# Small steps of the row norms and the root over channels moved to GpSimd, in a two-layer decoder step on eight cores

## The chip, the cores and the metric

One Trainium2 chip, all eight cores. Each core computes one prompt of 2048 tokens and 16 sampled tokens with the full weights; the cores don't talk to each other. The metric is the device time of the slowest core, in microseconds. The kernel before takes 1767.83 us, median of 3 runs (1767.78 to 1768.92).

## The reference, cut to what matters

```python
def _layer_norm(x, g, b):
    mu = jnp.mean(xf, axis=-1, keepdims=True); xc = xf - mu
    var = jnp.mean(xc * xc, axis=-1, keepdims=True)
    return xc * lax.rsqrt(var + LN_EPS) * g + b
def _odd_mixer(x, cache, w_in, conv_w, conv_b, ln_g, ln_b, w_out):
    z = x @ w_in
    g = z[..., :D_C] * jax.nn.sigmoid(z[..., D_C:])
    h, new_cache = _causal_dwconv(g, cache, conv_w, conv_b)      # 31 taps
    return jax.nn.silu(_layer_norm(h, ln_g, ln_b)) @ w_out, new_cache
def _conv_ffn(x, cache, w_gate, w_up, conv_w, conv_b, w_down):
    gate, new_cache = _causal_dwconv(x @ w_gate, cache, conv_w, conv_b)   # 3 taps
    return (jax.nn.silu(gate) * (x @ w_up)) @ w_down, new_cache
for l in range(2):            # layer 0: even mixer (S5 and spatial gating), layer 1: odd mixer
    x = _layer_norm(ALPHA * x + mixer(x), ln_mix_g[l], ln_mix_b[l])
    x = _layer_norm(ALPHA * x + _conv_ffn(x), ln_ffn_g[l], ln_ffn_b[l])
```

The model width is 1024, the ConvFFN's 2816. There are two kinds of norm in the changed parts: the four residual norms, over the 1024 values of a token, and the odd mixer's norm of the convolution's output, also over 1024 values, but held with channels on partitions.

## The kernel before, in words

The sequence is worked in two halves ("st" 0 and 1 in the code), of 1024 tokens each; the 16 sampled tokens ride with the second. Both halves of the even mixer's inside come first (0 to 290 us), then for each half: even mixer's output projection, ConvFFN 0, odd mixer, ConvFFN 1. Every engine has its program written out by hand in order; semaphores carry the dependences, and `SHARED` says which events share one. There is no planner.

**A projection with its row norm** (`pe_project`, `act_project`, `dve_project`, lines 830 to 886) goes by row blocks of 128 tokens: 8 in the first half, 8 and one of 16 tokens in the second. For a block TensorE makes two banks of 512 columns. VectorE adds the residual to each half (line 795, which also gives the sum of the half), ScalarE squares each half (783, with the sum of squares). Then, on VectorE, four steps on one column: mean (801), mean of squares (805), negative variance (807), minus epsilon (810). ScalarE takes the root (777), VectorE the reciprocal (816), then subtracts the mean and multiplies by the gain row (820, "gain" below) and multiplies by the reciprocal root and adds the bias row (823, "bias" below). VectorE's order is skewed: the residuals of block i, then reciprocal, gain and bias of block i−1, then the four small steps of block i. ScalarE's is: squares and root of block i, cast of block i−1 to bf16 (766), evacuation of block i−2 once turned (771). TensorE turns block i−2 (755, eight 128x128 matmuls) behind block i. The last two blocks are turned inside the stage that follows, behind its second and fourth item (`pe_late`, `act_late`).

Banks: 8, two a row block, free once the squares are taken. So TensorE can run some blocks ahead, but the turn of block i−2 ties it to the norms.

**The ConvFFN** (`pe_ffn`, 946) takes units of 256 columns; a unit's weights (`w_gu`, 1 MB as stored on chip) sit in one of three slots that all weight blocks share in a ring (`pool_w`, 914). An item is one 128-column block of one tile of tokens: eight matmuls for the gate (957), eight for the up projection (962). Tiles have 512 columns in the first half and 384, 384, 272 in the second. The first two units are interleaved, so unit 1 is wanted at the third item. GpSimd issues the loads, in order, each once its slot is free (`pool_ffn`, 937): unit 0's slot is free early, unit 1's and 2's when the projection's two weight blocks have been used for the last row block.

**The odd mixer** (`pe_odd`, `act_odd`, `dve_odd`) ends in a norm over channels. Sums come from TensorE (700, 702), variance and epsilon from VectorE (`dve_var`), the reciprocal root from ScalarE as Ln (732) and Exp (734), then VectorE centres each of the eight channel blocks (738) and multiplies each by the root (744, "scaling" below), and ScalarE applies Silu (1218). The first tile is done before the projection; the later ones three, three and two channel blocks at a time between its row blocks (`later_tiles`).

**Gain and bias rows** of the next norm (1 MB, `lngb`) are loaded by SyncE (`sp_gain`, 1097) into one buffer, GBT, after the last norm that uses it; only the first norm has a buffer of its own. At the change of halves SyncE also stores each row block of the output and loads the next half's residual rows (`sp_half_change`, 1113).

## Time and profile before

| | |
|---|---|
| runs | 1767.83 us (median of 3) |
| profiled execution | 1767.07 us |
| its span, core 3, the slowest | 1765.5 us (others 1743.8 to 1762.4) |
| TensorE matmul busy | 1537.5 us, 87% |
| VectorE | 1035.2 us, 59% |
| ScalarE | 873.6 us, 49% |
| GpSimd | 94.3 us, 5% |
| chain that ended last | TensorE 64%, VectorE 12%, DMA 8%, ScalarE 6% |

A busy share is an average over stages with different limits. A timeline row is the start, the time of one or of several merged instructions, engine, line, operation, what is written from what, shape and count; in brackets stands the idle time before it and what ended it. "arena" is all on-chip memory, "bank" any accumulation bank. DVE is VectorE, ACT ScalarE, PE TensorE, PEld its weight loads, POOL GpSimd, SP SyncE. The granted clock is the share of TensorE's full speed that the throttle gave in a stretch.

### The profile page before, as it was taken

What the parts mean: (1) busy time and instruction counts of PE and PEld (TensorE: products, weight loads), DVE (VectorE), ACT (ScalarE), POOL (GpSimd) and SP (SyncE); (2) the same over time, 40 slices, a digit from 0 to 9 for tenths busy, and PEclk for the clock granted to TensorE, in tenths of its full rate; (3) what the DMA queues carried; (4) which work ended last, traced back from release to release, by engine and by line L of the source; (5) the groups of instructions that cost most, each with busy time, mean ns of one, the idle gap of its engine ahead of it and who ended that gap; (6) DMA issues with size and microseconds to landing.
All of it is one profiled execution on the core that took longest, in us unless ns stands there. A gap on an engine that the chain in (4) does not pass through costs nothing.

```text
span 1765.5 us, 30619 instructions; the slowest of 8 cores (1743.8 to 1765.5 us)
## 1 busy us (share of the span) xinstructions
PE 1537.5 (87%) x9341; PEld 807.4 (46%) x9341; DVE 1035.2 (59%) x2100; ACT 873.6 (49%) x2145; POOL 94.3 (5%) x188
## 2 busy tenths in 40 slices
PE   4769777899999886699999789999898866899997
PEld 2435454344444432244444346665445422566643
DVE  7846775766644224866644677774433467667644
ACT  2555246755523235765531366663242368666521
POOL 2300010000000000000000000000000000000000
PEclk9979878999999987899999899999998978999999
DMA  9430125477810672076743347679127720577271
GB/s 159 74 55 1 38 52 150 84 120 117 123 25 1 141 170 55 10 148 111 133 116 108 114 87 119 115 127 27 7 69 175 153 68 1 113 130 122 36 45 61
DMA packets 57703, 157.09 MB, mean 89 GB/s; under 512 B 23355, under 2 KB 23611, under 8 KB 47977
## 3 DMA queue, kind: packets, MB, share of 16 engines
q0 software_dynamic: 17888, 93.89, 33.1%
q1 hardware_dynamic: 39657, 61.26, 15.6%
q8 instruction: 80, 1.31, 0.3%
q14 instruction: 78, 0.64, 0.1%
HBM read 231.43 MB, written 18.07 MB: 141 GB/s over the span
## 4 chain that ended last, share of the span: by engine, by line
PE 64%; DVE 12%; DMA 8%; issue 7%; ACT 6%; SPq 3%; DVEq 0%; POOL 0%; ACTq 0%; POOLq 0%
PE bank L957 17%; PE bank L962 16%; PE bank L983 16%; DMA arena<-gsd 3%; PE bank L1189 3%; PE bank L1163 2%; DVE arena L820 2%; PE bank L910 2%; PE bank L1168 2%; DMA gsd<-arena 1%; SPq L1084 1%; DMA cfs<-arena 1%; PE bank L1683 1%; DVE arena L795 1%; DMA arena<-c 1%
## 5 line engine op out<-in xcount | busy, mean ns | idle before, releaser
L957 PE MATMUL bank<-arena 128*128 128x512 bf16 (+2 forms) x1760 | 344.3, 339 | 8.8 <-DVE arena L1052 5.0
L962 PE MATMUL bank<-arena 128*128 128x512 bf16 (+2 forms) x1760 | 343.3, 338 | 0.8 <-DVE arena L1052 0.8
L983 PE MATMUL bank<-arena 128*128 128x512 bf16 (+1 forms) x1496 | 327.4, 380 | 0.0
L1060 DVE SCALAR_TENSOR_TENSOR arena<-arena 128x512 f32<-128x512 f32 (+2 forms) x220 | 141.8, 645 | 180.8 <-ACT arena L1023 179.4
L957 PEld LDWEIGHTS bank<-arena 128*128 128x128 bf16 x1760 | 171.2, 98 | 143.0 <-issue 10.5
L962 PEld LDWEIGHTS bank<-arena 128*128 128x128 bf16 x1760 | 172.2, 98 | 136.5 <-issue 2.2
L983 PEld LDWEIGHTS bank<-arena 128*128 128x128 bf16 (+1 forms) x1496 | 145.4, 98 | 174.3 <-issue 1.8
L1018 ACT COPY arena<-bank 128x512 f32<-128x512 f32 (+2 forms) x220 | 110.4, 502 | 217.8 <-PE bank L957 215.9
L795 DVE SCALAR_TENSOR_TENSOR arena<-arena,bank 128x512 f32<-128x512 f32 (+1 forms) x136 | 91.0, 685 | 176.0 <-PE bank L983 165.7
L783 ACT ACTIVATE bank<-arena 128x512 f32<-128x512 f32 (+1 forms) x136 | 81.3, 598 | 159.6 <-DVE arena L816 106.0
L1023 ACT ACTIVATE arena<-bank,arena 128x512 f32<-128x512 f32 (+2 forms) x220 | 155.0, 705 | 0.0
L1069 DVE SCALAR_TENSOR_TENSOR arena<-arena 128x512 f32<-128x512 f32 (+2 forms) x220 | 141.4, 643 | 18.8 <-issue 0.4
L910 PE MATMUL bank<-arena 128*128 128x512 bf16 (+1 forms) x544 | 137.6, 406 | 9.2 <-ACT arena L1218 8.0
L1052 DVE TENSOR_TENSOR arena<-arena,bank 128x512 bf16<-128x512 f32 (+2 forms) x220 | 126.8, 576 | 13.2 <-ACT arena L1002 13.0
L1002 ACT ACTIVATE arena<-arena 128x512 f32<-128x512 f32 (+2 forms) x220 | 122.7, 558 | 5.3 <-DVE arena L1069 5.2
L1189 PE MATMUL bank<-arena 128*32 128x512 bf16 x1024 | 73.2, 444 | 32.5 <-DMA arena<-gsd 29.8
L755 PE MATMUL bank<-arena 128*128 128x128 bf16 (+1 forms) x408 | 36.3, 221 | 70.2 <-ACT arena L766 65.4
L823 DVE SCALAR_TENSOR_TENSOR arena<-arena 128x1024 f32<-128x1024 f32 (+1 forms) x68 | 87.3, 1283 | 13.1 <-DVE arena L820 13.1
L910 PEld LDWEIGHTS bank<-arena 128*128 128x128 bf16 (+1 forms) x544 | 54.6, 102 | 82.3 <-issue 31.5
L820 DVE SCALAR_TENSOR_TENSOR arena<-arena 128x1024 f32<-128x1024 f32 (+1 forms) x68 | 86.0, 1265 | 4.5 <-DMA arena<-lngb 4.5
L1314 DVE TENSOR_TENSOR arena<-bank,arena 128x512 bf16<-128x512 f32 (+2 forms) x40 | 23.1, 582 | 107.7 <-ACT arena L1237 107.7
L777 ACT ACTIVATE arena<-arena 128x1 f32<-128x1 f32 (+1 forms) x68 | 13.8, 203 | 140.4 <-DVE arena L810 140.2
(254 smaller groups left out, 1730.4 us busy)
## 6 DMA issues: line engine op xcount, KB each, us to landing
arena<-w_gu POOLq DMA_DIRECT2D x44, 1024.0 KB, 10.5
...
arena<-lngb SPq DMA_DIRECT2D x8, 1024.0 KB, 7.5
...
arena<-w_inc POOLq DMA_DIRECT2D x8, 1024.0 KB, 11.0
...
```

Of the source, the lines that this page charges most:

```text
L820: dve.scalar_tensor_tensor(x, x, bn[:n, 12:13], gbt[:n, 0, :], ALU.subtract, ALU.mult).then_inc(*S.rgain(tag))
L910: ins = pe.matmul(bk, src[:, k, c:c + n], wv[:, k, :], start=k == 0, stop=k == 7)
L957: ins = pe.matmul(gb[:, :n], sv[:, k, j * 128:(j + 1) * 128], XB[:, k, c0:c0 + n], start=k == 0, stop=k == 7)
L962: ins = pe.matmul(ub[:, :n], sv[:, k, 256 + j * 128:256 + (j + 1) * 128], XB[:, k, c0:c0 + n], start=k == 0, stop=k == 7)
L983: ins = pe.matmul(bk, HID[:, k, c:c + n], WDN[:, k, h * 512:(h + 1) * 512], start=k == 0, stop=k == NH - 1)
L1002: act.activation(SG[r % 2][:, :n], AA[r % 2][:, :n], AF.Silu).then_inc(*S.silu(st, l, r))
L1018: act.copy(g[:, 2:2 + p], gb[:, :p]).then_inc(*S.gate_raw(st, l, r))
L1023: act.activation(aa[:, :n], gb[:, :n], AF.Identity, bias=colP(fcb + hj), scale=colP(fcw + 2 * NH + hj)).then_inc(*S.gate_lin(st, l, hj, ti))
L1052: dve.tensor_tensor(HID[:, hj, c0:c0 + n], SG[r % 2][:, :n], bank(("u", st, l, hj, ti))[:, :n], ALU.mult).then_inc(*S.hid(st, l, hj, ti))
L1060: dve.scalar_tensor_tensor(aa[:, :p], g[:, 1:1 + p], colP(fcw + NH + hj), aa[:, :p], ALU.mult, ALU.add).then_inc(*S.tap1(st, l, r))
L1069: dve.scalar_tensor_tensor(aa[:, :p], g[:, 0:p], colP(fcw + hj), aa[:, :p], ALU.mult, ALU.add).then_inc(*S.tap0(st, l, r))
L1189: ins = pe.matmul(bk[32 * q:32 * q + 32, :], lw[:, q * 8 + tg, :], gs[:, q, c0 + 4 * tg:c0 + 4 * tg + 512], start=tg == 0, stop=tg == 7, t ...
```

## The change

The four small steps, the root and the reciprocal of every row norm become six dependent operations on GpSimd: the two sums, the mean, its square, the difference, maximum and epsilon, and a power with exponent −0.5. VectorE keeps residual, gain and bias, and waits for the mean ahead of gain and for the power ahead of bias. The odd mixer's reciprocal root over channels becomes one power on GpSimd for each tile, in place of Ln and Exp. GpSimd's program is reordered, so that its weight loads stand between row norms: in a mixer's projection unit 0's load, then (in the odd mixer) the powers over channels, the norms of all row blocks but the last, unit 1's load, the last block's norm, then the ConvFFN's other loads. The gain rows of the second half's first norm get a buffer that lies over the ConvFFN's Silu and sampled-token buffers, and are loaded once the first half's last hidden block has been made; for that, two Silu of the second half's first ConvFFN wait for the last bias of the norm.

```diff
--- before.py
+++ after.py
@@ -82,15 +82,15 @@
     "pe_setup": ("bmm", "km"),
     "vnorm": ("v_bn", "v_mv", "v_eps", "v_rstd", "v_off", "v_norm", "v_g", "vn", "gbias0", "gbias", "gtok0", "gtok"),
     "s5_vec": ("md", "wad", "scan", "dm", "fs1", "fs2", "fs"),
...
+    "pool_ops": ("half", "ln_rs", "rsums", "rmean", "rmv", "rpos", "reps", "rrs", "p_first", "zl", "pc"),
     "pe_sample": ("rowsum", "usm", "s0t", "xss", "yss", "yts", "zms", "sntm", "gtok_tr", "fst_tr", "swap"),
     "act_sample": ("us", "s0b", "ye_s", "gl_s", "gbf_s", "sg_s", "snt", "gss", "fst"),
     "vec_sample": ("sns0", "tq", "sns", "ya_s"),
     "ln_vec": ("rb", "ln_m2", "ln_var", "ln_eps", "ln_sub", "hat"),
-    "ln_act": ("sq", "ln_log", "ln_rs"),
+    "ln_act": ("sq",),
     "ln_pe": ("st_m", "st_e"),
-    "row_vec": ("res", "rmean", "rmsq", "rmv", "reps", "rrs", "rgain", "aff"),
-    "row_act": ("rsq", "rsd", "xbt", "xb"),
+    "row_vec": ("res", "rgain", "aff"),
+    "row_act": ("rsq", "xbt", "xb"),
     "row_pe": ("proj", "xtr"),
 }
 SHARED_BY = {event: sem for sem, events in SHARED.items() for event in events}
@@ -479,11 +479,15 @@
     HID = F_.take([128, NH, NCOL], BF16)
     GRR = [F_.take([128, 2 + 512]) for _ in range(3)]
     AA = [F_.take([128, 512]) for _ in range(2)]
+    SG_W = F_.w
     SG = [F_.take([128, 512]) for _ in range(2)]
     CF = F_.take([128, NH, NS * 2])
     NEWG = F_.take([128, NH, NS])
+    CFP_W = F_.w
     CFP = F_.take([128, NH, 2])
     WDN = F_.take([128, NH, 1024], BF16)
+    GBT1 = view(SG_W, [128, 2, 1024])
+    assert SG_W + 2048 <= CFP_W
 
 
     XROWS = [view(STG_W + 6144 + 1024 * i, [128, 1024]) for i in range(8)]
@@ -726,12 +730,10 @@
         dve.wait_ge(*S.ln_var[tag])
         dve.tensor_scalar(m2, m2, 0.0, LN_EPS, ALU.max, ALU.add).then_inc(*S.ln_eps(tag))
 
-    def act_rs(act, tag, n):
+    def pool_rs(pool, tag, n):
         m2, rs = ln_bufs(tag, n)
-        act.wait_ge(*S.ln_eps[tag])
-        act.activation(m2, m2, AF.Ln).then_inc(*S.ln_log(tag))
-        act.wait_ge(*S.ln_log[tag])
-        act.activation(rs, m2, AF.Exp, scale=-0.5).then_inc(*S.ln_rs(tag))
+        pool.wait_ge(*S.ln_eps[tag])
+        pool.tensor_tensor(rs, m2, SGN[:, 4:5].to_broadcast([128, n]), ALU.pow).then_inc(*S.ln_rs(tag))
 
     def dve_centre(dve, tag, n, k, x):
 
@@ -771,11 +773,6 @@
             act.copy(XB[:, 4 * h:4 * h + 4, c:c + n], bank(("xtr", tag, h))[:, 0:4 * n].rearrange("p (a b) -> p a b", a=4)
                      ).then_inc(*S.xb(tag, h))
 
-    def act_root(act, tag, i, n):
-        bn = RBN[i % 2]
-        act.wait_ge(*S.reps[tag])
-        act.activation(bn[:n, 15:16], bn[:n, 14:15], AF.Sqrt, scale=-1.0).then_inc(*S.rsd(tag))
-
     def act_row_sq(act, tag, i, n):
         bn = RBN[i % 2]
         for h in range(2):
@@ -783,44 +780,51 @@
             act.activation(bank(("p", tag, h))[:n, :], X32R[i][:n, 512 * h:512 * h + 512], AF.Square, scale=1.0 / 32.0,
                            accum_out=bn[:n, 2 + h:3 + h]).then_inc(*S.rsq(tag, h))
 
-    def dve_row_stats(dve, tag, i, n, src, wait_x):
+    def gain_of(tag):
+        return GBT0 if tag[:3] == (0, "mix", 0) else GBT1 if tag[:3] == (1, "mix", 0) else GBT
+
+    def dve_row_res(dve, tag, i, n, h, src, wait_x):
         bn = RBN[i % 2]
         x = X32R[i]
-        if i >= 2:
-            dve.wait_ge(*S.aff[tag[:3] + (i - 2,)])
-        wait_x(i)
-        for h in range(2):
-            f = slice(512 * h, 512 * h + 512)
-            dve.wait_ge(*S.proj[tag, h])
-            dve.scalar_tensor_tensor(x[:n, f], src(i)[:n, f], ALPHA, bank(("p", tag, h))[:n, :], ALU.mult, ALU.add,
-                                     accum_out=bn[:n, h:h + 1]).then_inc(*S.res(tag, h))
-
-    def dve_row_var(dve, tag, i, n):
+        f = slice(512 * h, 512 * h + 512)
+        if h == 0:
+            if i >= 2:
+                dve.wait_ge(*S.aff[tag[:3] + (i - 2,)])
+            wait_x(i)
+        dve.wait_ge(*S.proj[tag, h])
+        dve.scalar_tensor_tensor(x[:n, f], src(i)[:n, f], ALPHA, bank(("p", tag, h))[:n, :], ALU.mult, ALU.add,
+                                 accum_out=bn[:n, h:h + 1]).then_inc(*S.res(tag, h))
+
+    def pool_row(pool, tag, i, n):
         bn = RBN[i % 2]
-        dve.wait_ge(*S.res[tag, 1])
-        dve.tensor_scalar(bn[:n, 12:13], bn[:n, 0:1], bn[:n, 1:2], 1.0 / 1024.0, ALU.add, ALU.mult
-                          ).then_inc(*S.rmean(tag))
-        dve.wait_ge(*S.rmean[tag])
-        dve.wait_ge(*S.rsq[tag, 1])
-        dve.tensor_scalar(bn[:n, 4:5], bn[:n, 2:3], bn[:n, 3:4], None, ALU.add).then_inc(*S.rmsq(tag))
-        dve.wait_ge(*S.rmsq[tag])
-        dve.scalar_tensor_tensor(bn[:n, 13:14], bn[:n, 12:13], bn[:n, 12:13], bn[:n, 4:5], ALU.mult, ALU.subtract
-                                 ).then_inc(*S.rmv(tag))
-        dve.wait_ge(*S.rmv[tag])
-        dve.tensor_scalar(bn[:n, 14:15], bn[:n, 13:14], 0.0, LN_EPS, ALU.min, ALU.subtract).then_inc(*S.reps(tag))
-
-    def dve_row_norm(dve, tag, i, n):
+        pool.wait_ge(*S.rsq[tag, 1])
+        pool.tensor_tensor(bn[:n, 4:6], bn[:n, 0:3:2], bn[:n, 1:4:2], ALU.add).then_inc(*S.rsums(tag))
+        pool.wait_ge(*S.rsums[tag])
+        pool.tensor_scalar(bn[:n, 12:13], bn[:n, 4:5], 1.0 / 1024.0, None, ALU.mult).then_inc(*S.rmean(tag))
+        pool.wait_ge(*S.rmean[tag])
+        pool.tensor_tensor(bn[:n, 13:14], bn[:n, 12:13], bn[:n, 12:13], ALU.mult).then_inc(*S.rmv(tag))
+        pool.wait_ge(*S.rmv[tag])
+        pool.tensor_tensor(bn[:n, 6:7], bn[:n, 5:6], bn[:n, 13:14], ALU.subtract).then_inc(*S.rpos(tag))
+        pool.wait_ge(*S.rpos[tag])
+        pool.tensor_scalar(bn[:n, 14:15], bn[:n, 6:7], 0.0, LN_EPS, ALU.max, ALU.add).then_inc(*S.reps(tag))
+        pool.wait_ge(*S.reps[tag])
+        pool.tensor_tensor(bn[:n, 16:17], bn[:n, 14:15], SGN[:n, 4:5], ALU.pow).then_inc(*S.rrs(tag))
+
+    def dve_row_gain(dve, tag, i, n):
         bn = RBN[i % 2]
         x = X32R[i][:n, :]
-        dve.wait_ge(*S.rsd[tag])
-        dve.reciprocal(bn[:n, 16:17], bn[:n, 15:16]).then_inc(*S.rrs(tag))
         if i == 0:
             dve.wait_ge(*S.gbt[tag[:3]])
-        gbt = GBT0 if tag[:3] == (0, "mix", 0) else GBT
-        dve.scalar_tensor_tensor(x, x, bn[:n, 12:13], gbt[:n, 0, :], ALU.subtract, ALU.mult).then_inc(*S.rgain(tag))
+        dve.wait_ge(*S.rmean[tag])
+        dve.scalar_tensor_tensor(x, x, bn[:n, 12:13], gain_of(tag)[:n, 0, :], ALU.subtract, ALU.mult
+                                 ).then_inc(*S.rgain(tag))
+
+    def dve_row_bias(dve, tag, i, n):
+        bn = RBN[i % 2]
+        x = X32R[i][:n, :]
         dve.wait_ge(*S.rgain[tag])
         dve.wait_ge(*S.rrs[tag])
-        dve.scalar_tensor_tensor(x, x, bn[:n, 16:17], gbt[:n, 1, :], ALU.mult, ALU.add).then_inc(*S.aff(tag))
+        dve.scalar_tensor_tensor(x, x, bn[:n, 16:17], gain_of(tag)[:n, 1, :], ALU.mult, ALU.add).then_inc(*S.aff(tag))
 
 
 
@@ -864,13 +868,15 @@
         for tag, i, c, n in tags:
             if between:
                 between(i)
-            dve_row_stats(dve, tag, i, n, src, wait_x)
+            for h in range(2):
+                dve_row_res(dve, tag, i, n, h, src, wait_x)
             if i >= 1:
                 t2, i2, _, n2 = tags[i - 1]
-                dve_row_norm(dve, t2, i2, n2)
-            dve_row_var(dve, tag, i, n)
+                dve_row_gain(dve, t2, i2, n2)
+                dve_row_bias(dve, t2, i2, n2)
         tag, i, c, n = tags[-1]
-        dve_row_norm(dve, tag, i, n)
+        dve_row_gain(dve, tag, i, n)
+        dve_row_bias(dve, tag, i, n)
 
     def act_project(act, st, which, l, before=None):
         tags = row_tags(st, which, l)
@@ -879,7 +885,6 @@
             if before:
                 before(i)
             act_row_sq(act, tag, i, n)
-            act_root(act, tag, i, n)
             if turned and i >= 1:
                 t2, i2, c2, n2 = tags[i - 1]
                 act_cast(act, t2, i2, n2)
@@ -934,14 +939,31 @@
         pool.dma_start(out=WDN[:, 2 * b:2 * b + 2, :].rearrange("p a b -> p (a b)"), in_=D["w_dn"][l, b]
                        ).then_inc(*S["wdn%d" % b].dma(st, l))
 
+    def pool_gu(pool, st, l, un):
+        pool_w(pool, ("gu", st, l, un), D["w_gu"][l, un], ("up_mm", (st, l, un * 2 + 1, tiles_of(st)[-1][2])))
+
+    def pool_mix_rows(pool, st, l):
+        tags = row_tags(st, "mix", l)
+        pool_gu(pool, st, l, 0)
+        if l == 1:
+            for tag, c0, n, ti in stage_tiles(st, "c", 1):
+                pool_rs(pool, tag, n)
+        for tag, i, c, n in tags[:-1]:
+            pool_row(pool, tag, i, n)
+        pool_gu(pool, st, l, 1)
+        tag, i, c, n = tags[-1]
+        pool_row(pool, tag, i, n)
+
     def pool_ffn(pool, st, l):
-        lt = tiles_of(st)[-1][2]
-        for un in range(11):
-            pool_w(pool, ("gu", st, l, un), D["w_gu"][l, un], ("up_mm", (st, l, un * 2 + 1, lt)))
-            if un >= 2:
-                pool_down(pool, st, l, un - 2)
+        for un in range(2, 11):
+            pool_gu(pool, st, l, un)
+            pool_down(pool, st, l, un - 2)
         for b in range(9, 11):
             pool_down(pool, st, l, b)
+
+    def pool_ffn_rows(pool, st, l):
+        for tag, i, c, n in row_tags(st, "ffn", l):
+            pool_row(pool, tag, i, n)
 
     def pe_ffn(pe, st, l):
         for r, (hj, c0, n, ti) in enumerate(ffn_items(st)):
@@ -999,6 +1021,8 @@
             if r >= 2:
                 h2, _, _, t2 = items[r - 2]
                 act.wait_ge(*S.hid[st, l, h2, t2])
+            if (st, l) == (1, 0) and r < 2:
+                act.wait_ge(*S.aff[(1, "mix", 0, ROW_LAST[1])])
             act.activation(SG[r % 2][:, :n], AA[r % 2][:, :n], AF.Silu).then_inc(*S.silu(st, l, r))
 
         for r, (hj, c0, n, ti) in enumerate(items):
@@ -1098,8 +1122,7 @@
 
         if before:
             sp.wait_ge(*S.aff[before + (ROW_LAST[before[0]],)])
-        gbt = GBT0 if ln == (0, "mix", 0) else GBT
-        sp.dma_start(out=gbt.rearrange("p a b -> p (a b)"), in_=D["lngb"][LN_ROW[ln[1:]]]).then_inc(*S.gbt.dma(ln))
+        sp.dma_start(out=gain_of(ln).rearrange("p a b -> p (a b)"), in_=D["lngb"][LN_ROW[ln[1:]]]).then_inc(*S.gbt.dma(ln))
 
     def sp_load_x(sp, st, i):
         src, rows, c = x_rows(st)[i]
@@ -1114,10 +1137,11 @@
         sp_load_x(sp, 1, 8)
         sp.wait_ge(*S.up_mm[0, 1, NH - 1, LT0])
         sp.dma_start(out=XB, in_=YMD).then_inc(*S.ym_in.dma(0))
+        sp.wait_ge(*S.hid[0, 1, NH - 1, LT0])
+        sp.wait_ge(*S.gbt[0, "ffn", 1])
+        sp_gain(sp, (1, "mix", 0), None)
         for i in range(8):
             sp_store_y(sp, 0, i)
-            if i == 7:
-                sp_gain(sp, (1, "mix", 0), (0, "ffn", 1))
             if i:
                 sp.wait_ge(*S["ystored%d" % (i - 1)][0])
                 sp_load_x(sp, 1, i - 1)
@@ -1139,10 +1163,11 @@
 
     CCC_DST = lambda q: (lambda k0, nk: CC[:, k0:k0 + nk, q * 120:(q + 1) * 120])
 
-    def pool_odd(pool, st):
+    def pool_inc(pool, st, un):
         lt = tiles_of(st)[-1][2]
-        for un in range(4):
-            pool_w(pool, ("inc", st, un), D["w_inc"][un], ("glu_b", (st, un * 2 + 1, lt)))
+        pool_w(pool, ("inc", st, un), D["w_inc"][un], ("glu_b", (st, un * 2 + 1, lt)))
+
+    def pool_outc(pool, st):
         for blk in range(2):
             pool_w(pool, (("outc", st), blk), D["w_oc"][blk], ("proj", ((st, "mix", 1, ROW_LAST[st]), blk)))
 
@@ -1263,7 +1288,6 @@
                 if gi == 2:
                     act_c_sq(act, st, cs[i])
         tl = stage_tiles(st, "c", 1)
-        act_rs(act, tl[0][0], tl[0][2])
         for step in cs[len(PASSES[2]):]:
             act_c_sq(act, st, step)
         if st == 1:
@@ -1271,9 +1295,6 @@
             act.wait_ge(*S.trs[("ccs",), 0, 1])
         for k in range(8):
             act_hb(act, tl[0][0], tl[0][2], k)
-        for tag, c0, n, ti in tl[1:]:
-            act_rs(act, tag, n)
-
         def later_tiles(i):
             for tag, c0, n, ti in tl[1:]:
                 if c0 // 128 - 3 <= i < c0 // 128:
@@ -2531,14 +2552,22 @@
         pool.wait_ge(*S.ident0[0])
         pool.affine_select(ident, ident, pattern=[[-1, 128]], compare_op=ALU.not_equal, fill=1.0, base=0,
                            channel_multiplier=1).then_inc(*S.ident(0))
+        pool.memset(SGN[:, 4:5], -0.5).then_inc(*S.half(0))
         pool.memset(halo_ffn, 0.0).then_inc(*S.zero_halo(0))
         pool_even(pool)
         for st in range(2):
-            if st:
-                pool_out(pool, st)
+            pool_mix_rows(pool, st, 0)
             pool_ffn(pool, st, 0)
-            pool_odd(pool, st)
+            for un in range(3):
+                pool_inc(pool, st, un)
+            pool_ffn_rows(pool, st, 0)
+            pool_inc(pool, st, 3)
+            pool_outc(pool, st)
+            pool_mix_rows(pool, st, 1)
             pool_ffn(pool, st, 1)
+            if st == 0:
+                pool_out(pool, 1)
+            pool_ffn_rows(pool, st, 1)
 
     def sp_program(sp):
         sp_even(sp)
```

## Rows read from the trace of the kernel before

**Rows 1.** Timeline of VectorE, even mixer's projection: start us, us, engine, line.

```profile
304.37 0.69 DVE L795 SCALAR_TENSOR_TENSOR arena<-arena,bank 128x512 f32<-128x512 f32 x1
...
305.59 0.16 DVE L816 RECIPROCAL arena<-arena 128x1 f32<-128x1 f32 x1
305.67 1.27 DVE L820 SCALAR_TENSOR_TENSOR arena<-arena 128x1024 f32<-128x1024 f32 x1
...
308.32 0.21 DVE L801 TENSOR_SCALAR arena<-arena 128x1 f32<-128x1 f32 x1
...
309.60 0.69 DVE L795 SCALAR_TENSOR_TENSOR arena<-arena,bank 128x512 f32<-128x512 f32 x1
```

**Rows 2.** Groups by line, ScalarE: busy us, mean ns | idle before us.

```profile
L777 ACT ACT_TABLE_LOAD x15 | 19.2, 1283 | 16.7 <-DVE arena L810 16.7
...
L1218 ACT ACT_TABLE_LOAD x11 | 14.1, 1283 | 5.3 <-DVE arena L744 5.1
```

**Rows 3.** Timeline of VectorE, odd mixer's projection, second half.

```profile
1453.79 1.28 DVE L823 SCALAR_TENSOR_TENSOR arena<-arena 128x1024 f32<-128x1024 f32 x1 [0.18 <-DVE arena L820]
...
1480.13 0.21 DVE L805 TENSOR_SCALAR arena<-arena 128x1 f32<-128x1 f32 x1 [1.68 <-ACT bank L783]
...
1504.89 1.28 DVE L823 SCALAR_TENSOR_TENSOR arena<-arena 128x1024 f32<-128x1024 f32 x1 [0.18 <-DVE arena L820]
```

**Rows 4.** The timelines of SyncE and VectorE at the change of halves.

```profile
988.27 0.38 SPq L1102 DMA_DIRECT2D arena<-lngb  x1
...
996.59 1.28 DVE L820 SCALAR_TENSOR_TENSOR arena<-arena 128x1024 f32<-128x1024 f32 x1 [4.47 <-DMA arena<-lngb]
```

**Rows 5.** The timeline of TensorE at the start of a ConvFFN.

```profile
332.70 1.89 PE L957 MATMUL bank<-arena 128*128 128x512 bf16 x8
...
340.16 1.89 PE L957 MATMUL bank<-arena 128*128 128x512 bf16 x8
...
349.84 1.89 PE L957 MATMUL bank<-arena 128*128 128x512 bf16 x8 [0.82 <-ACT arena L771]
```

**Rows 6.** Timelines of GpSimd and TensorE, second weight block.

```profile
329.79 0.53 POOL L919 DMA_DIRECT2D arena<-w_gu  x1 [51.01 <-PE bank L910]
...
1042.75 1.46 PE L957 MATMUL bank<-arena 128*128 128x384 bf16 x8 [2.03 <-DMA arena<-w_gu]
...
1516.83 2.72 PE L957 MATMUL bank<-arena 128*128 128x384 bf16 x8 [3.75 <-DVE arena L1052]
```

**Rows 7.** DMA issues between 329 and 331 us: KB each, us to landing.

```profile
arena<-w_gu POOLq DMA_DIRECT2D x1, 1024.0 KB, 10.2
```

**Rows 8.** The timelines of GpSimd and VectorE: GpSimd's small operations.

```profile
1.47 0.29 POOL L2532 TENSOR_SCALAR_AFFINE_SELECT arena<-arena 128x128 f32<-128x128 f32 x1 [0.21 <-POOL arena L2530]
...
63.11 1.89 POOL L1512 CAST arena<-arena 128x2048 bf16<-128x2048 f32 x1 [5.28 <-DVE arena L2252]
...
221.76 0.69 DVE L2368 TENSOR_TENSOR arena<-arena 128x512 bf16<-128x512 f32 x1 [0.24 <-DVE arena L2360]
221.87 0.64 POOL L1494 COPY arena<-arena 128x4 bf16<-128x4 bf16 x1
```

**Rows 9.** The timeline of ScalarE in the even mixer's projection.

```profile
330.98 1.14 ACT L766 CAST arena<-arena 128x512 bf16<-128x512 f32 x2
```

**Rows 10.** Timeline of VectorE, odd mixer's projection, first half.

```profile
710.08 1.28 DVE L823 SCALAR_TENSOR_TENSOR arena<-arena 128x1024 f32<-128x1024 f32 x1 [0.18 <-DVE arena L820]
...
749.41 1.28 DVE L823 SCALAR_TENSOR_TENSOR arena<-arena 128x1024 f32<-128x1024 f32 x1 [0.18 <-DVE arena L820]
```

**Rows 11.** Busy time by window: us, PE, PEld, DVE, ACT, POOL, granted clock.

```profile
1516.00:1518.00 2.00, 1.17 (x4) 0.58 (x5) 1.35 (x3) 1.85 (x7) 0.00 (x0) 0.61 0.88 332
```

**Rows 12.** The timeline of VectorE around the odd mixer's norm over channels.

```profile
685.06 4.86 DVE L738 TENSOR_TENSOR arena<-arena,bank 128x512 f32<-128x512 f32 x8
...
1438.79 0.36 DVE L727 TENSOR_SCALAR arena<-arena 128x384 f32<-128x384 f32 x1
...
1442.37 1.49 DVE L744 TENSOR_TENSOR arena<-arena 128x384 f32<-128x384 f32 x3
```

1 line of the change is left out of this document (removed).

## The prediction

> **What bounds the kernel now.** I read the page first (busy shares, then the chain that ended last), then the timeline of each engine through the four stages in which a mixer's output is projected row by row (even mixer at 292 to 340 us and 980 to 1040 us, odd mixer at 693 to 756 us and 1435 to 1511 us; first half, then second half of the sequence), then the waits and the DMA issues there. The chain is mostly TensorE inside the ConvFFN; there, and in the down projection (9.5 us of matmuls a row block), the row norms lie beside TensorE and are worth nothing. In the four mixer projections it is another engine that repeats.
>
> In the even mixer's, VectorE repeats every 5.23 us [rows 1]: residual half at 304.37, next row block's at 309.60. TensorE needs 16 matmuls of 0.216 us and a turn of 0.45, 3.9 us. Within 5.23 us, the small steps from 308.32 to the next residual take 1.28 and the reciprocal 0.08. In the odd mixer's, ScalarE reloads its table twice a row block, Sqrt and Silu in turn: 15 loads before the root, 11 before Silu, 1.28 us each [rows 2], and VectorE waits for the squares behind them (1.68 us in the row at 1480.13 [rows 3]). At the change of halves the first gain waits 4.47 us for its weights [rows 4], since they go into the buffer that the last norm still reads. Behind each projection the ConvFFN wants its second weight block almost as soon as it lands [rows 5 to 7].
>
> **The change part by part.** The profiled execution took 1767.07 us (span 1765.5), 0.8 under the median of 1767.83; I sum against it and call the offset 1.
>
> Row period. What is left to VectorE is two residual halves 1.22, gain 1.45, bias 1.20: 3.87 us, just under TensorE's 3.9. But bias now waits for six dependent operations on GpSimd. No row shows these. The nearest dependent pair there leaves 0.21 us between the end of one and the start of the next [rows 8], and a free copy takes 0.19, so 0.40 an operation; the ends are 0.32 (VectorE's spacing for such steps, from 308.32 on [rows 1]) and 0.8 (a GpSimd step that meets VectorE, 0.64 in [rows 8], with its gap). I take 0.45, near the free pair. The second thing is that collision: the copy at 221.87 took 0.64, not 0.19, and ended with the VectorE operation of two on-chip operands that had started at 221.76 [rows 8]. Gain and bias are such operations (x and the gain row), 1.28 us each [rows 1, 3]; a residual half reads a bank instead. Start the clock at a residual half of row block i+1. The squares of row block i end near 3.3 us of the period before (ScalarE casts at once, 1.1 [rows 9], turns 0.96, then squares 1.22), run into bias, and the first step is held to 0. Steps two and three end at 0.6 and 1.05, the fourth is caught by gain (1.22 to 2.49) and ends at 2.65, five and the power end near 3.6, bias runs 3.65 to 4.85. If the fourth slips in ahead of gain it is 4.4. I take 4.6 us; the ends are 3.9 (no hold, TensorE the bound) and 6.6 (0.8 an operation). The Trainium skill, "SBUF — State Buffer", Who interferes with whom, says that a VectorE instruction with two SBUF inputs and a GpSimd instruction that reads SBUF exclude each other for a whole instruction. The trace agrees (0.64 against 0.19); without that rule the period would be 3.9, and the sum some 11 us lower.
>
> Even mixer, first half. Up to row block 3, TensorE's fill allows 1.7 us; four further row blocks at 5.23 − 4.6 give 2.5: −4.2.
>
> Even mixer, second half. The gain weights now go to a buffer of their own, loaded a stage before, so the 4.47 us wait [rows 4] goes. Next late is the first row's mean, behind its squares: gain at 990.9 not 996.59, its bias (six steps, held by gain) ends at 994.8 not 999.3: −4.5. TensorE restarts from a shorter idle: another −1.3. Five row blocks × 0.63: −3.1. Together −8.9. The last norm of the stage before is longer on GpSimd, +0.3.
>
> Odd mixer, first half. Row block 0's small steps go (−1.65 with their wait for squares). Bias of block 0 starts at 710.08 and of block 6 at 749.41 [rows 10], 39.3 us. The next two keep centring and scaling beside them (three blocks at 0.61 twice, 3.6, then two, 2.4, over 3.87): 7.3 with their gaps and 6.1, where they took 8.6 and 7.4; then four at 4.6: 31.8. −7.5, with the start −9.2. ScalarE without loads needs 5.3 and is hidden.
>
> Odd mixer, second half. Bias 0 to bias 7 takes 1453.79 to 1504.89, 51.1 us [rows 3]. Without loads ScalarE needs 5.1 a block (three Silu, squares, cast, turn), so VectorE sets it: 3.87 plus centring and scaling (0.92 a pair at 384 columns, 0.70 at 272): 5.7, 6.0, 6.0, 5.3, then 3 × 4.6: 36.8. −14.3; block 0, no longer behind a load and the small steps, −3.3. Together −17.6.
>
> Against it: a moved load. The ConvFFN's second weight block (w_gu, unit 1) sits in GpSimd's order. Before, only its slot held it, free 2.9 us ahead of the ConvFFN's first matmul: issue 329.79, first matmul 332.70, landing 10.2 us after issue, wanted at 340.16 [rows 5 to 7]. So it has no slack now, and in the second half TensorE already waits 2.03 us for it [rows 6]. After, it stands behind the norm chain of the last row block but one. That chain ends 1.8 us after the first matmul of the ConvFFN (both follow from bias of the block before: matmul at +1.65, chain at +3.5), so it lands at +12.2 where +7.5 (halves of 512 columns) or +5.8 (384) is wanted. First half: item 4 began 17.1 us after the first matmul (349.84 − 332.70); after it is 12.2 + 6.9 of matmuls + 0.6 turn + 1.3 of ScalarE = 21.0, +3.9, twice. Second half: item 3 at 12.4 and 12.8, after 14.8: +2.4, +2.0. Then the clock. After TensorE's 3.75 us idle the eight matmuls at 1516.83 took 2.72 us instead of 1.46, granted clock 0.61, partly the level of 1.2 GHz [rows 6, 11]; some 1.9 us each time. Three stages get such an idle anew: +5.7. Together +18.0. Silu's table load after the projection goes in three stages, but it lies under this wait.
>
> The root over channels: one power of 512 columns twice, 384 four times in all with 272 (384, 384, 272), for Ln, Exp and loads. No row shows a power. Below, a pass at the rate of the free cast (128x2048 in 1.89 us [rows 8]) is 0.92 ns a column, 0.5 us for 512. Above, a logarithm, a product and an exponential of forty such passes are 37 ns, 19 us. I take twelve passes, 11 ns: 5.6 us for 512, 4.2 for 384, an estimate from that row, and the largest unknown. What hides it: the eight centrings, 4.86 us for 512 [rows 12], 3.7 for 384; for the later tile in the second half 1439.1 to 1442.37, 3.3 us [rows 12]; about 5 in the first. Over the cover: 0.7 + 0.5 + 0.9 + 0.6: +3. The Trainium skill, "GPSIMD Engine Reference", Elementwise — side-by-side cycle accounting, gives bodies of more than two operations a rate of about 3 operations per cycle; by it a power of 40 would be an estimated 11 ns a column as well, of 130 some 36. No run here shows it.
>
> All else at nothing: norms beside the down projection (9.5 us cover; if GpSimd needed more, that block would pay), the end of the program (four steps, a root and a reciprocal against six steps held by gain: within 0.3), Silu's new wait in the second half, which the cast ahead of it has already paid.
>
> Sum: −4.2 − 8.9 − 9.2 − 17.6 = −39.9; +18.0 + 3 + 0.3 = −18.6; 1767.07 − 18.6 = 1748.5, with the offset 1749 us.
>
> **Rivals.**
> (a) Slower: the power over channels is slow. Beyond the cover each ns a column costs 1.8 us up to the last tile, 2.1 with it; the gain is gone at some 22 ns (11 us for 512 columns), and at 37 ns it is 1800 us. For: no GpSimd row here does more than one simple step. Against: twelve passes fit.
> (b) The six steps are slow, 0.8 us each: period 6.6, sixteen row blocks × 2.0 = +32, 1781 us. It decides from a period of 5.8. For: holds of 0.64 [rows 8]. Against: the free ones of 0.19.
> (c) The moved load costs nothing: the chain of the last row but one ends early, or it lands faster than 10.2. 1731 us. Against: the order is strict.
> (d) The change doesn't do what it says about tables: loads stay in the odd mixer. ScalarE then remains its bound, +14, 1763 us. Against: Square runs under either table without a load, and only Sqrt and Ln take Silu's away.
>
> **How the numbers follow.** Forecast 0.58 (1738 to 1760), (a) 0.14, (b) 0.11, (c) 0.11, (d) 0.06. Some of (a) and (b) lies below their break-even points. The measurement tells 0.2%, 3.5 us. Faster 0.80, same 0.04, slower 0.16. The range reaches to the near part of (b) and takes in most of (c): 1728 to 1778.
>
> **What would show it.** Right: VectorE's period near 4.6 us in the even mixer; GpSimd steps of 0.2 us, and of over 1 us where gain or bias runs; no table load between the projection's rows; the first gain of the second half at once; TensorE waiting 5 to 6 us for w_gu after two ConvFFN items in four places, with a lower clock behind it. Wrong: a period over 5.2; a power of 512 columns over 11 us, with scaling waiting for it; no wait for w_gu; a table load before each root's successor.

## The result, and the profile after

The changed kernel takes 2048.30 us, median of four runs (2041.20 to 2187.83), against 1768.38 (1767.78 to 1769.46) beside it: 1.1565 times the time before, 95% interval 1.1534 to 1.1596. In the run of 2187.83 us the cores of one die showed a lower granted clock than the others (0.80 against 0.87), and it is left out of the ratio. Forecast were 1749 us and a range of 1728 to 1778. The page of the changed kernel: span, busy times, two of the 40-slice rows, and two groups by line (busy us, mean ns | idle before us and what ended it).

```profile
span 2039.7 us, 30582 instructions; the slowest of 8 cores (2024.4 to 2039.7 us)
PE 1541.2 (76%) x9341; PEld 809.8 (40%) x9341; DVE 983.8 (48%) x1760; ACT 819.3 (40%) x2036; POOL 601.8 (30%) x602
PE   5587788999998302189999889999975100799997
POOL 1200113001200698831002510012004899500012
PEclk9789779999998656599999999999988555899998
L736 POOL TENSOR_TENSOR arena<-arena 128x512 f32<-128x512 f32 (+2 forms) x5 | 330.7, 66142 | 85.8 <-DVE arena L731 85.8
L746 DVE TENSOR_TENSOR arena<-arena 128x512 f32<-128x512 f32 (+2 forms) x40 | 21.2, 588 | 266.5 <-POOL arena L736 191.1
```

The two holes in TensorE's row (slices 14 to 17 and 31 to 35) lie where GpSimd is at 4 to 9 tenths: the odd mixers. There L736, the power over channels, takes 330.7 us in five instructions, and VectorE's scaling (L746) waits for it. TensorE's own busy time hardly moved (1537.5 to 1541.2 us); VectorE's fell by 51 us (1035.2 to 983.8), as its small steps are gone. The granted clock in the holes falls to 0.5 and 0.6. The timeline of the changed kernel in the first half's odd mixer, GpSimd and VectorE (start us, us):

```profile
680.85 82.01 POOL L736 TENSOR_TENSOR arena<-arena 128x512 f32<-128x512 f32 x1 [32.69 <-DVE arena L731]
682.14 4.86 DVE L740 TENSOR_TENSOR arena<-arena,bank 128x512 f32<-128x512 f32 x8
763.03 4.90 DVE L746 TENSOR_TENSOR arena<-arena 128x512 f32<-128x512 f32 x8 [76.03 <-POOL arena L736]
770.87 81.92 POOL L736 TENSOR_TENSOR arena<-arena 128x512 f32<-128x512 f32 x1 [8.01 <-DVE arena L731]
```

One power of 512 columns takes 82 us. VectorE's eight centrings (L740), the cover that the forecast counted [rows 12], last 4.86. The groups of L736 by shape, changed kernel:

```profile
L736 POOL TENSOR_TENSOR arena<-arena 128x512 f32<-128x512 f32 x2 | 163.9, 81966 | 40.7 <-DVE arena L731 40.7
L736 POOL TENSOR_TENSOR arena<-arena 128x384 f32<-128x384 f32 x2 | 123.1, 61546 | 45.1 <-DVE arena L731 45.1
L736 POOL TENSOR_TENSOR arena<-arena 128x272 f32<-128x272 f32 x1 | 43.7, 43689 | 0.0
```

82.0, 61.5 and 43.7 us over 512, 384 and 272 columns are 160 ns a column each time. The rest of the change runs much as forecast. The timelines of GpSimd and VectorE in the even mixer, which answer to [rows 1]:

```profile
315.05 1.12 POOL L801 TENSOR_TENSOR arena<-arena 128x2 f32<-128x2 f32 x1 [1.36 <-ACT bank L780]
316.34 0.23 POOL L803 TENSOR_SCALAR arena<-arena 128x1 f32<-128x1 f32 x1 [0.16 <-POOL arena L801]
316.71 0.19 POOL L805 TENSOR_TENSOR arena<-arena 128x1 f32<-128x1 f32 x1
317.05 0.19 POOL L807 TENSOR_TENSOR arena<-arena 128x1 f32<-128x1 f32 x1
317.40 0.22 POOL L809 TENSOR_SCALAR arena<-arena 128x1 f32<-128x1 f32 x1 [0.16 <-POOL arena L807]
317.77 1.53 POOL L811 TENSOR_TENSOR arena<-arena 128x1 f32<-128x1 f32 x1
...
307.51 0.69 DVE L795 SCALAR_TENSOR_TENSOR arena<-arena,bank 128x512 f32<-128x512 f32 x1 [0.25 <-DVE arena L827]
...
310.19 1.29 DVE L827 SCALAR_TENSOR_TENSOR arena<-arena 128x1024 f32<-128x1024 f32 x1 [0.18 <-DVE arena L819]
311.73 0.69 DVE L795 SCALAR_TENSOR_TENSOR arena<-arena,bank 128x512 f32<-128x512 f32 x1 [0.25 <-DVE arena L827]
316.37 0.69 DVE L795 SCALAR_TENSOR_TENSOR arena<-arena,bank 128x512 f32<-128x512 f32 x1 [0.25 <-DVE arena L827]
317.59 1.28 DVE L819 SCALAR_TENSOR_TENSOR arena<-arena 128x1024 f32<-128x1024 f32 x1
319.41 1.29 DVE L827 SCALAR_TENSOR_TENSOR arena<-arena 128x1024 f32<-128x1024 f32 x1 [0.54 <-POOL arena L811]
```

Free steps are 0.34 to 0.37 us apart. The power of one column is 0.57 us when free (at 308.55), here 1.53, as it runs into the gain pass of 317.59, so bias waits 0.54. VectorE's period is 4.22 us (307.51 to 311.73), where it waits for no other engine, and 4.64 in the next (311.73 to 316.37).

### The profile page after: what moved, and what is told of

It reads as the page before. It is cut to its first block, busy times and chain, and to the rows that moved or that the text cites. A ratio compares the mean times of both kernels' runs of the same rounds, so it can differ in the third digit from the quotient of the medians.

```text
span 2039.7 us, 30582 instructions; the slowest of 8 cores (2024.4 to 2039.7 us)
## 1 busy us (share of the span) xinstructions
PE 1541.2 (76%) x9341; PEld 809.8 (40%) x9341; DVE 983.8 (48%) x1760; ACT 819.3 (40%) x2036; POOL 601.8 (30%) x602
## 4 chain that ended last, share of the span: by engine, by line
PE 58%; issue 12%; POOL 10%; DVE 8%; DMA 8%; ACT 3%; SPq 1%; DVEq 0%; POOLq 0%; ACTq 0%
PE bank L1005 16%; PE bank L979 15%; PE bank L984 15%; POOL arena L736 8%; DMA arena<-gsd 3%; PE bank L1214 2%; DMA arena<-w_gu 2%; PE bank L1188 2%; PE bank L1193 2%; PE bank L915 1%; DMA gsd<-arena 1%; DVE arena L827 1%; PE bank L1704 1%; DMA arena<-c 1%; PE bank L1654 1%
## 5 line engine op out<-in xcount | busy, mean ns | idle before, releaser
L979 PE MATMUL bank<-arena 128*128 128x512 bf16 (+2 forms) x1760 | 348.1, 341 | 19.6 <-DMA arena<-w_gu 17.4
L736 POOL TENSOR_TENSOR arena<-arena 128x512 f32<-128x512 f32 (+2 forms) x5 | 330.7, 66142 | 85.8 <-DVE arena L731 85.8
L984 PE MATMUL bank<-arena 128*128 128x512 bf16 (+2 forms) x1760 | 347.2, 341 | 0.0
L924 POOL DMA_DIRECT2D arena<-w_gu x44 | 24.4, 555 | 505.4 <-PE bank L984 427.2
L746 DVE TENSOR_TENSOR arena<-arena 128x512 f32<-128x512 f32 (+2 forms) x40 | 21.2, 588 | 266.5 <-POOL arena L736 191.1
L801 POOL TENSOR_TENSOR arena<-arena 128x2 f32<-128x2 f32 (+1 forms) x68 | 29.1, 429 | 355.4 <-ACT bank L780 355.3
L819 DVE SCALAR_TENSOR_TENSOR arena<-arena 128x1024 f32<-128x1024 f32 (+1 forms) x68 | 87.1, 1280 | 39.8 <-POOL arena L803 39.8
```

What stands on the lines that cost most here:

```text
L736: pool.tensor_tensor(rs, m2, SGN[:, 4:5].to_broadcast([128, n]), ALU.pow).then_inc(*S.ln_rs(tag))
L979: ins = pe.matmul(gb[:, :n], sv[:, k, j * 128:(j + 1) * 128], XB[:, k, c0:c0 + n], start=k == 0, stop=k == 7)
L984: ins = pe.matmul(ub[:, :n], sv[:, k, 256 + j * 128:256 + (j + 1) * 128], XB[:, k, c0:c0 + n], start=k == 0, stop=k == 7)
```

## The experiments

Ratios are to the kernel before, run on the same chip beside each kernel, with 95% intervals. Medians of that kernel were 1762 to 1766 us there. T in an expectation is the theory under test, R1 and R2 are its rivals. Four questions were open: whether the power is all of the loss, what sets its price, whether the rest of the change gains what was forecast, and by which part.

**1. The root over channels back on ScalarE (the rest as changed).**

```diff
-        pool.tensor_tensor(rs, m2, SGN[:, 4:5].to_broadcast([128, n]), ALU.pow).then_inc(*S.ln_rs(tag))
...
+        act.activation(m2, m2, AF.Ln).then_inc(*S.ln_log(tag))
+        act.wait_ge(*S.ln_log[tag])
+        act.activation(rs, m2, AF.Exp, scale=-0.5).then_inc(*S.ln_rs(tag))
```

> The changed kernel with one part undone: the root over channels of the odd mixer is again a logarithm and an exponential on ScalarE; the small steps of the row norms, the third gain buffer and the early weight load stay as changed. Theory T (all of the loss is the power over channels, 160 ns per column in the changed kernel's trace, 330.7 us over five tiles, of which by the forecast's formula (1792e - 16.9) + (272e - 5.65) with e = 0.160 some 305 us end up on the path): 2045 - 305 + 2 for the logarithm and exponential that come back, 1738 to 1750 us. Rival R1 (the power is hidden in part and the small steps of the norms or the late weight load lose time of their own): above 1770 us. Rival R2 (the power cost more than its own length, since TensorE came back at its lower clock after each stop): below 1735 us.

Measured 1736.29 us, 0.9831 (0.9794 to 0.9868). Without the power the change gains 27 us. That is 2 us below T's range of 1738 to 1750; by the ratio it is 1738 beside the 1768 of the first chip, at its lower end. R1 is out. R2's "below 1735" lies inside the interval, so a few us of price beyond the power's own length are not excluded.

**2. The same place, a multiply in place of the power** (the kernel leaves the root out).

```diff
-        pool.tensor_tensor(rs, m2, SGN[:, 4:5].to_broadcast([128, n]), ALU.pow).then_inc(*S.ln_rs(tag))
+        pool.tensor_tensor(rs, m2, SGN[:, 4:5].to_broadcast([128, n]), ALU.mult).then_inc(*S.ln_rs(tag))
```

> The changed kernel with one word changed: the operation over channels on GpSimd multiplies by the constant instead of raising to its power, with the same operands, shapes, waits and place (so the root itself is left out). Theory T (the price is that of the power operation): a multiply of 512 columns lies by GpSimd's rows (a cast of 2048 columns 3.08 us, 1.5 ns per column) near 0.8 to 1.5 us, so the kernel runs within 8 us of the one with the root back on ScalarE, 1735 to 1755 us. Rival R1 (any operation of GpSimd on two 32-bit operands, one of them a repeated column, is slow, or GpSimd is held up by VectorE's use of the memory port during the centring): the operation still takes tens of us and the time stays over 1800 us.

Measured 1736.74 us, 0.9842 (0.9811 to 0.9873). Groups by shape of this kernel:

```profile
L736 POOL TENSOR_TENSOR arena<-arena 128x512 f32<-128x512 f32 x2 | 2.1, 1058 | 45.6 <-DVE arena L731 45.6
L736 POOL TENSOR_TENSOR arena<-arena 128x384 f32<-128x384 f32 x2 | 1.6, 824 | 47.9 <-DVE arena L731 47.9
```

Place, operands, waits and GpSimd's queue cost next to nothing: the kernel lies 0.5 us beside experiment 1's, and one word makes 82 us out of 1.06. Against the changed kernel the time differs by 312 us between the medians and 305 between the ratios (the changed kernel ran on another chip). So R1 is out.

**3. The power on half the columns, and on half the partitions** (the other half is multiplied, its root left out).

```diff
...
+        pool.tensor_tensor(rs[:, :h], m2[:, :h], SGN[:, 4:5].to_broadcast([128, h]), ALU.pow)
+        pool.tensor_tensor(rs[:, h:], m2[:, h:], SGN[:, 4:5].to_broadcast([128, n - h]), ALU.mult
+                           ).then_inc(*S.ln_rs(tag))
```
```diff
...
+        pool.tensor_tensor(rs[64:], m2[64:], c[64:], ALU.mult).then_inc(*S.ln_h(tag))
+        pool.wait_ge(*S.ln_h[tag])
+        pool.tensor_tensor(rs[:64], m2[:64], c[:64], ALU.pow).then_inc(*S.ln_rs(tag))
...
```

> The changed kernel, where the power over channels is taken of the first half of each tile's columns and the rest is multiplied by the constant (that half of the root is left out). Theory T (the price is 160 ns for each column of a power, and all of it is on the path, as the whole takes 311 us of a sum of 330.7): 2048 less 165, 1875 to 1890 us. Rival R1 (a power has a large fixed price, paid once for each instruction however many columns, and the three widths seen so far only look linear): above 1920 us.

> The changed kernel, where the power over channels is taken of all columns but on 64 partitions alone, and the other 64 are multiplied by the constant (their root is left out). Theory T (the price goes by columns, all partitions being worked on side by side): 82 us for 512 columns again, 2040 to 2055 us. Rival R1 (the price goes by elements): 41 us for 512 columns, 1875 to 1890 us.

Half the columns: 1881.22 us, 1.0673 (1.0642 to 1.0704). Half the partitions: 2045.92 us, 1.1619 (1.1582 to 1.1655). Groups by shape, first kernel, then second:

```profile
L737 POOL TENSOR_TENSOR arena<-arena 128x256 f32<-128x256 f32 x2 | 82.3, 41165 | 41.0 <-DVE arena L731 41.0
L737 POOL TENSOR_TENSOR arena<-arena 128x136 f32<-128x136 f32 x1 | 22.0, 22027 | 0.0
```
```profile
L739 POOL TENSOR_TENSOR arena<-arena 64x512 f32<-64x512 f32 x2 | 163.9, 81940 | 0.3
```

41.2 us for 256 columns and 22.0 for 136, but 81.9 for 512 columns on 64 partitions. The price goes by the column and has next to no fixed part (41.165 − 256 × 0.1593 = 0.4 us); fewer partitions save nothing. The two kernels ran on one chip and lie 164.7 us apart, for 165.4 us of power left out (half of 330.7): beyond the cover, all of it is on the path. Theory T held in both.

**4. The power alone, in the kernel before** (`pool_rs` behind the first w_gu block, `act_rs` gone).

> The kernel before with one part of the change alone: the root over channels as a power on GpSimd, queued behind the first block of w_gu. Theory T (its loss is its own and does not depend on the other parts): 1768 + 290 to 320 us, 2058 to 2088 us. Rival R1 (the small steps on GpSimd add to it, being queued behind it): clearly less than 280 us over the kernel before.

Measured 2051.9 us, 1.1629 (1.1593 to 1.1666): 289 us more, just under T's 290 to 320 and not under the 280 of R1. Alone it costs some 20 us less than on top of the other parts (305 to 312). I did not separate why. That what the kernel before loses in its odd mixers to table loads and small steps (experiments 6 and 7) passes inside the wait for the power would fit, but isn't shown.

**5. The second w_gu block one row block earlier** (with the root on ScalarE), run on two chips.

```diff
-        for tag, i, c, n in tags[:-1]:
+        for tag, i, c, n in tags[:-2]:
             pool_row(pool, tag, i, n)
         pool_gu(pool, st, l, 1)
-        tag, i, c, n = tags[-1]
-        pool_row(pool, tag, i, n)
+        for tag, i, c, n in tags[-2:]:
+            pool_row(pool, tag, i, n)
```

> As the kernel with the root back on ScalarE, and GpSimd issues the second block of w_gu before the small steps of the last two rows of a mixer instead of before those of the last row only. The forecast held 12.2 us of waits for that block and 5.7 us of lower clock after them, at four places; a row period is 4.6 us, so one row earlier covers each of the waits of 2.0 to 5.8 us nearly whole. Theory T (the block is late by the time GpSimd waits for the last rows): 8 to 17 us below the kernel without the earlier issue. Rival R1 (the block's place in memory is not free before the last projection matmuls or another transfer is in front of it, so that it lands no earlier): the same time within 2 us.

> The kernel with the root back on ScalarE and the earlier second block once more, beside the two others of this call on one chip. All theories: 0.976 of the kernel before, within 0.3%, 1718 to 1727 us.

Measured 1721.10 us, 0.9758 (0.9726 to 0.9790), and 1715.16 us, 0.9733 (0.9710 to 0.9756), 42 and 47 us under the kernel before: the fastest kernel of this case. The first is 15 us under experiment 1's on the same chip, inside T's 8 to 17; the second time lies below the 1718 to 1727 expected, its ratio 0.3% under 0.976. The timeline of TensorE in the first ConvFFN, first of experiment 1's kernel, then of this one (second chip):

```profile
335.23 0.61 PE L759 MATMUL bank<-arena 128*128 128x128 bf16 x8
338.35 2.48 PE L978 MATMUL bank<-arena 128*128 128x512 bf16 x7 [2.51 <-DMA arena<-w_gu]
340.62 3.03 PE L983 MATMUL bank<-arena 128*128 128x512 bf16 x8
343.49 1.89 PE L978 MATMUL bank<-arena 128*128 128x512 bf16 x8
```
```profile
336.08 0.61 PE L759 MATMUL bank<-arena 128*128 128x128 bf16 x8
336.54 1.89 PE L978 MATMUL bank<-arena 128*128 128x512 bf16 x8
338.26 1.89 PE L983 MATMUL bank<-arena 128*128 128x512 bf16 x8
339.99 1.89 PE L978 MATMUL bank<-arena 128*128 128x512 bf16 x8
```

Here the wait goes, and so do the two slow sets of matmuls behind it (2.48 us for seven and 3.03 for eight, against 1.89 for eight). The group of such waits, total us, times, longest, first of experiment 1's kernel, then of this one:

```profile
PE bank L978 <- DMA arena<-w_gu: 19.4, 4, 7.0
PE bank L978 <- DMA arena<-w_gu: 1.3, 2, 0.8
```

**6. The table loads back** (with the root on ScalarE).

```diff
         for h in range(2):
             act.wait_ge(*S.res[tag, h])
+            if h == 1:
+                act.activation(bn[:n, 15:16], SGN[:n, 5:6], AF.Sqrt)
...
```

> The kernel with the root back on ScalarE and one thing added: a needless square root of one column in every row of the norms, between the two squares, that nothing waits for. It brings back ScalarE's table loads (15 at the rows and 9 more at the sigmoids, 1.28 us each) without bringing back a wait between engines. Theory T (a good part of the gain in the odd mixers, forecast 9.2 and 17.6 us together with the small steps, is from the table loads, as ScalarE sets the pace there): 8 to 20 us above the kernel with the root back on ScalarE. Rival R1 (the gain is from VectorE's and the shortened chain between the engines; ScalarE has room for the loads): within 4 us of it.

Measured 1750.52 us, 0.9916 (0.9886 to 0.9946), 14 over experiment 1 (15 by the ratios, with an interval of some 8 either way); T's 8 to 20 holds. The added roots take 0.20 us of ScalarE each, so the loads alone are worth at most that. The 15 and 11 table loads of [rows 2] are back, where experiment 1 had none and 4; its timeline of ScalarE in the odd mixer:

```profile
703.52 1.28 ACT L1244 ACT_TABLE_LOAD   x1 [0.29 <-DVE arena L748]
...
707.67 1.28 ACT L783 ACT_TABLE_LOAD   x1
...
711.36 1.28 ACT L1244 ACT_TABLE_LOAD   x1 [0.56 <-DVE arena L748]
```

**7. Four of the small steps back on VectorE** (against experiment 5's kernel): `dve_row_var` with mean, mean square, variance and epsilon behind the gain and bias passes, the power of one column alone on GpSimd.

> The kernel with the root back on ScalarE and the earlier second block, and four of the small steps of each row (mean, mean square, variance, epsilon) back on VectorE behind the gain and bias of the row before, as in the kernel before; the power of one column stays on GpSimd. Theory T (what is left of the gain when table loads, 14 us, and the gain buffer, 3 to 5 us, are taken off some 45 us is VectorE's: the four steps stand in its queue behind the gain and bias passes, 68 rows): 10 to 25 us above the kernel with the earlier block, 1731 to 1746 us. Rival R1 (the rest is from the power in place of square root and reciprocal, one crossing of engines less, and it does not matter who does the four steps): within 4 us of it.

Measured 1743.98 us, 0.9883 (0.9860 to 0.9906), 28.8 over experiment 5's. T's mechanism, though more than its upper end of 25. It was not the power in place of root and reciprocal. The stretches in the table below hold 21 of the 29 us; where the rest lies is open.

**8. The third gain buffer, alone and taken away.** The first is the kernel before with the buffer GBT1 and its early load; the second is experiment 5's kernel without them.

> The kernel before with one part of the change alone: the norm gains of the second half's first mixer go to a third buffer in memory that is idle then, and are loaded under the last matmuls of the half before. Theory T (the first gain/bias pass of that mixer no longer waits 4.47 us, TensorE starts again 1.3 us sooner): 4 to 6 us under the kernel before. Rival R1 (the wait was hidden behind the other rows, or the load now delays another transfer): the same time within 1.5 us.

> The kernel with the root back on ScalarE and the earlier second block, without the third gain buffer: the gains of the second half's first mixer are loaded after the last row of the half before, as in the kernel before. Theory T (the wait of 4.47 us at the first gain pass comes back, and TensorE's late restart with it): 4 to 6 us above the kernel with the earlier block. Rival R1 (it was hidden, as the run with that part alone leaves open): within 1.5 us of it.

Alone: 1758.99 us, 0.9986 (0.9958 to 1.0014), which tells no gain from one of 5 us. Taken away: 1727.60 us, 0.9796 (0.9771 to 0.9821), 12.4 over experiment 5's kernel, twice what I expected. Its first gain pass in the second half, which answers to [rows 4]:

```profile
983.94 1.29 DVE L821 SCALAR_TENSOR_TENSOR arena<-arena 128x1024 f32<-128x1024 f32 x1 [11.07 <-DMA arena<-lngb]
```

The wait is 11.07 us there, where it was 4.47. Two things lengthen it. The load is issued when the last norm of the half before is done, and VectorE is ready for the gain 1.9 us after that issue, where it was 3.85: that makes 1.9 of the 6.6 us. The other 4.7 are the load's own: from its issue to the gain pass it takes 13.0 us (970.95 to 983.94), where it took 8.3 (988.27 to 996.59 [rows 4]); on the eight cores it is 11.2 to 13.9 against 5.7 to 8.7. What is new beside it is a block of w_gu, the next ConvFFN's unit 0. The change moved it behind the last row norm; before, it was issued 84 us ahead of the gain load. The timelines of GpSimd in the kernel before, then of GpSimd and SyncE in this one:

```profile
904.50 0.53 POOL L919 DMA_DIRECT2D arena<-w_gu  x1 [13.29 <-PE bank L962]
```
```profile
969.00 0.64 POOL L926 DMA_DIRECT2D arena<-w_gu  x1
970.95 0.69 SPq L1122 DMA_DIRECT2D arena<-lngb  x1
```

Both are 1 MB, issued 1.95 us apart. That the two loads slow each other is the likely reason; no run took them apart. Either way the buffer is worth more with the rest of the change than without.

**9. SyncE's queue in another order, in the kernel before.** On the slowest core the second half's down projection of ConvFFN 0 had shrunk from 94.2 us (first to last residual) to 85.9 in experiment 1's kernel, which no step of the forecast held. There, in the kernel before, ScalarE stands in front of a staging place and VectorE behind ScalarE's squares. The timelines of the three engines, kernel before:

```profile
1249.74 0.84 ACT L642 COPY arena<-bank 16x512 f32<-16x512 f32 x2 [15.96 <-DMA cfs<-arena]
1251.92 0.21 DVE L805 TENSOR_SCALAR arena<-arena 128x1 f32<-128x1 f32 x1 [10.85 <-ACT bank L783]
1253.82 1.19 PE L755 MATMUL bank<-arena 128*128 128x128 bf16 x8 [6.46 <-ACT arena L766]
```

The edit moves the stores to cfp and the copy to cfs behind the three cfs row stores.

> The kernel before with one thing changed that is no part of the change: in the second half's ConvFFN SyncE issues the three stores of the new samples' rows first, and the two transfers to cfp and the copy to cfs, whose issue holds its queue for 22.5 and 11.2 us, after them. Theory T (8.8 us of the gain, in the second half's first down projection, came from VectorE no longer waiting for ScalarE's squares: ScalarE stands 15.96 us before a copy of sample rows whose staging place is freed late by SyncE's queue, VectorE 10.85 us behind it, TensorE 6.46 us behind both): with the queue in the other order the row that took 20.03 us takes about 10, and the kernel is 6 to 10 us faster than the one before. Rival R1 (the gain in that stretch is from the six small steps' time on VectorE, and ScalarE's wait only fills room): the same time within 2 us.

Measured 1763.41 us, 0.9999 (0.9981 to 1.0017). The waits of ScalarE are gone and the stretch is 85.9 us on all eight cores, yet the time stays within its interval of 3 us. In the kernel before ScalarE had such a wait on every core, 5.6 to 16.0 us, but the stretch was 84.5 to 86.6 us on six of them, 89.9 on one and 94.2 on one; in the changed kernel it was 91.3 to 95.5 on three. So the wait mostly stays without effect, and a few cores of an execution run long. My theory fell: those 8 us were one core's bad luck in one profile, and no part of the gain beyond 3 us.

## Why the prediction was wrong, step by step

It failed in one term of its sum, the "+3" for the root over channels. The step in it was "I take twelve passes, 11 ns". The measured 160 ns a column is 14 times that and 4.3 times the upper end of 37 ns ("forty such passes"), so the range was wrong by the same step. The mechanism was in the text, as rival (a), with 14 chances in 100 and 1800 us at 37 ns. Its slopes were right. 1.8 us for each ns a column up to the last tile and 2.1 with it, less the cover, give 308 us at 160 ns, and 1749 − 3 + 308 = 2054; experiment 2 measured 305 to 312, and the kernel took 2048.3. What misled me was the unit. A count of passes at the rate of a simple operation was an assumption that no row bore out, and "Against: twelve passes fit" only repeated it. The Trainium skill, "GPSIMD Engine Reference", Elementwise — side-by-side cycle accounting, gives such bodies roughly 3 operations a cycle; the estimates of 11 ns for 40 operations and 36 for 130 that I had worked out from it seemed to agree. The 160 ns measured here disagree with both, and the measurement decides; whether the count of operations or their rate is off, no run here tells.

The other terms are read off the same stretches of both kernels: from the start of a projection's first residual half to that of its last bias on VectorE's timeline, median of the eight cores, in us. Columns: kernel before, experiment 1, 5 (second chip), 6, 7, and 5's without the gain buffer.

| projection | before | exp. 1 | exp. 5 | exp. 6 | exp. 7 | no buffer | forecast | exp. 1 − before |
|---|---|---|---|---|---|---|---|---|
| even mixer, 1st half | 43.4 | 38.8 | 39.2 | 39.9 | 42.7 | 39.2 | −4.2 | −4.6 |
| odd mixer, 1st half | 56.0 | 46.7 | 46.3 | 49.5 | 52.5 | 46.6 | −9.2 | −9.3 |
| last down projection of 1st half and even mixer, 2nd half | 130.7 | 121.4 | 121.6 | 121.7 | 125.0 | 131.7 | −8.9, +0.3 | −9.3 |
| odd mixer, 2nd half | 65.7 | 49.5 | 49.5 | 57.1 | 57.3 | 49.6 | −17.6 | −16.2 |

- **Row period and small steps.** Forecast 4.6, measured 4.57 in the median over the cores, but made up in another way, so the agreement is in part luck. The forecast left VectorE 3.87 us of its own, with bias to next residual at 1.20. Measured are 4.22 where it waits for no other engine, as the residual now stands right behind the bias that it waits for (0.25; 1.54 from 310.19 to 311.73), where four small steps lay between them. The collision with gain, forecast for the fourth step, catches the power instead and adds 0.36 (bias waits 0.54 and not 0.18), and only in some periods; without it the period would be 4.2, not 3.9. The 0.45 taken for an operation is an average of 0.35 free and up to 1.5 held. The sum of the four stretches is −39.4 against −39.6. Which part earns it: without table loads the two odd mixers gain 2.8 and 7.6 us (experiment 6 less 1), and the small steps off VectorE 3.5, 6.2, 3.4 and 7.8 us (experiment 7 less 5).
- **The late w_gu block, "+18.0".** The four waits came where they were forecast, 2.6 to 5.8 us long in the changed kernel; in its first ConvFFN item 4 began 20.4 us after the first matmul (347.84 − 327.46) for a forecast of 21.0. By time the size was right: taking the waits away gained 0.73 and 0.98% on two chips, 13 and 17 us, each give or take 8.
- **The gain buffer, "−4.5 … another −1.3".** The place was right, its worth undersized: 10.1 us of stretch (131.7 − 121.6) and 12.4 us of time, since the wait it removes had grown to 11.07. The sum had no term for the block of unit 0 that the change moved beside the gain load (experiment 8); the buffer took that cost away again, and so the stretch of −9.3 agrees with the forecast's −8.6 though both terms in it were off.
- **Rival (b)**, slow steps, fell (median period 4.6, not 6.6); **(c)**, a load that costs nothing, fell with experiment 5; **(d)** too: no table load stands between the projections' row blocks.
- **Small slips in the sums.** 3.87 + 3.6 is 7.5 and not 7.3, 12.2 + 5.7 is 17.9, and the four parts of the root's +3 make 2.7; none moves the forecast by as much as 1 us.
- **The whole without the root.** −39.9 + 18.0 + 0.3 would have given 1746 us; experiment 1 gives 0.9831 of 1768, 1738, and experiment 2 gives 1740; 1746 lies just outside the first interval (1732 to 1745) and at the edge of the second.
